# A two-layer hybrid block on one core: third weight chunk in halves, first gather bank by bank, hidden transposes placed inside the next chunk, picked rows in three buffers

### What does this kernel compute?

```python
def swiglu(x, w_gate, w_up, w_down):
    return (jax.nn.silu(x @ w_gate) * (x @ w_up)) @ w_down
...
    logits = (xt @ router_w).astype(jnp.float32) + router_b.astype(jnp.float32)
    top_logit, top_e = lax.top_k(logits, TOP_K)
    gate = jax.nn.softmax(top_logit, axis=-1)
...
    for l in range(DEPTH):
        h = rmsnorm(x, attn_norm_g[l])
        x = x + hybrid_mixer(h, w_in[l], b_in[l], ...)
        h = rmsnorm(x, ffn_norm_g[l])
        if l % 2 == 0:
            x = x + swiglu(h, ffn_w_gate[j], ffn_w_up[j], ffn_w_down[j])
        else:
            x = x + moe_swiglu(h, router_w[j], router_b[j], moe_w_gate[j], moe_w_up[j], moe_w_down[j])
    return rmsnorm(x, final_norm_g)
```

### Which lines change?

Four things are changed; shapes, arithmetic and the amount of data stay the same.

- The third chunk of the first layer gets a semaphore for the first half of its load, and is rounded, subtracted and used by halves: TensorE begins on its first two k-tiles (first row tile) once those are split.
- The gather of expert 0 by selection matmuls goes bank by bank (hi part and lo part of a bank together) instead of all hi parts and then all lo parts.
- The transposes of hidden slice i-1 (for i from 2) stand in the middle of the first chunk of `gu` i instead of behind `dn` i-2. Slice 0 stays behind the first chunk of `gu` 1, and the last slice behind `dn` 9. ScalarE's and VectorE's splits of the transposed slice move with it. On VectorE three weight splits per expert (at `gu` 0, `gu` 10 and `dn` 9) are placed behind the small operation of that step; before, one was (at `gu` 0, not for expert 0).
- The picked rows go to three buffers (two of them the halves of `xs`, free by then) with a semaphore each, so that three indirect DMAs start without waiting for an addition; the additions stand at `dn` 4, 5, 6 and 8 instead of 5, 6, 7 and 8. The DMAs also wait for the gather transposes of the last pair of experts.

```diff
--- before.py
+++ after.py
@@ -134,7 +134,9 @@
...
     def next_hidden(kind, i, c):
-        return i + 1 if kind == "dn" and i + 1 < NF else 0 if (kind, i, c) == ("gu", 1, 0) else None
+        if (kind, c) == ("gu", 0) and i:
+            return i - 1
+        return NF - 1 if (kind, i) == ("dn", NF - 2) else None
@@ -312,6 +314,10 @@
...
+        def picked(j):
+
+            return prow[:, :] if j == 2 else xs[:, j % 2 if j < 2 else 0, :]
+
         def sel(t, x):
@@ -392,6 +398,7 @@
...
         piece_in = [sem(f"first_piece_in{i}") for i in range(len(PIECES))]
+        half_in = sem("third_chunk_first_half_in")
         h0_hi = sem("first_h_hi_ready")
@@ -404,7 +411,7 @@
...
         picks_ready = sem("row_numbers_ready")
-        rows_in = sem("picked_rows_in")
+        rows_in = [sem(f"picked_rows_in{i}") for i in range(2 * NT)]
         rows_added = sem("picked_rows_added")
@@ -491,7 +498,8 @@
...
                     c = slice(h * CK // 2, (h + 1) * CK // 2)
-                    sp.dma_start(slot_raw(g, False)[:, c], dense_d[g, h]).then_inc(raw_in[g % RM], 16)
+                    sp.dma_start(slot_raw(g, False)[:, c], dense_d[g, h])\
+                        .then_inc(half_in if (g, h) == (RM - 1, 0) else raw_in[g % RM], 16)
@@ -653,14 +661,16 @@
...
                 pool.dma_start(y_rows[e * P:(e + 1) * P, :], yrow[:, :]).then_inc(y_out, 16)
+            b, k = FILL[(0, E - 2), "gather", 3]
+            pool.wait_ge(full[b], k + 1)
             pool.wait_ge(zero_in, 16)
...
             for j in range(2 * NT):
-                if j:
-                    pool.wait_ge(rows_added, j)
-                pool.indirect_dma_start(out=prow[:, :], out_offset=None, in_=y_rows,
+                if j == 3:
+                    pool.wait_ge(rows_added, 1)
+                pool.indirect_dma_start(out=picked(j), out_offset=None, in_=y_rows,
                                         in_offset=bass.IndirectOffsetOnAxis(ap=row_u[:, j:j + 1], axis=0))\
-                    .then_inc(rows_in, 16)
+                    .then_inc(rows_in[j], 16)
@@ -718,7 +728,10 @@
...
                         await_drained(l, left, i)
-                pe.wait_ge(lo_ready, n + 1)
+                if n == RM - 1:
+                    pe.wait_ge(piece_lo, KT - 1)
+                else:
+                    pe.wait_ge(lo_ready, n + 1)
                 if name in FEATURE_MAJOR:
@@ -746,6 +759,8 @@
...
                             k = 4 * c + kk
+                            if (n, t, kk) == (RM - 1, 0, 2):
+                                pe.wait_ge(lo_ready, n + 1)
                             for pa, (a, r) in enumerate(for_3):
@@ -1154,12 +1169,9 @@
...
                     part(q, 0)
-                    if not first:
-                        part(q, 1)
-                if first:
-                    for q in range(4):
+                    if first:
                         pe.wait_ge(xl_ready, NT * (q // 2 + 1))
-                        part(q, 1)
+                    part(q, 1)
@@ -1202,6 +1214,8 @@
...
                             k = 4 * c + kk
+                            if kk == 2 and c == 0 and i > 1:
+                                rows_hidden_T(l, x, i - 1)
                             for pa, (a, r) in enumerate(for_3):
@@ -1229,7 +1243,7 @@
...
                     ih = next_hidden(kind, i, c)
-                    if ih is not None and (e, ih) != (E - 1, NF - 1):
+                    if ih == 0 or ih == NF - 1 and e < E - 1:
                         rows_hidden_T(l, x, ih)
@@ -1280,7 +1294,16 @@
...
                     g = nsplit[0]
-                    act.wait_ge(raw_in[g % RM], 32 * (g // RM + (g % RM > 1)))
+                    if g == RM - 1:
+                        c = slice(0, CK // 2)
+                        act.wait_ge(half_in, 16)
+                        copy(w_hi[:, g, c], slot_raw(g, False)[:, c]).then_inc(piece_hi, 1)
+                        c = slice(CK // 2, CK)
+                        act.wait_ge(raw_in[g], 16)
+                        copy(w_hi[:, g, c], slot_raw(g, False)[:, c]).then_inc(hi_ready, 1)
+                        nsplit[0] += 1
+                        continue
+                    act.wait_ge(raw_in[g % RM], 32 * (g // RM + (g % RM > 1)) - 16 * (g % RM == RM - 1))
                     if g >= RS:
@@ -1652,6 +1675,15 @@
...
                     g = nsplit[0]
+                    if g == RM - 1:
+                        c = slice(0, CK // 2)
+                        dve.wait_ge(piece_hi, KT - 1)
+                        tt(w_lo[:, g, c], slot_raw(g, False)[:, c], w_hi[:, g, c], ALU.subtract).then_inc(piece_lo, 1)
+                        c = slice(CK // 2, CK)
+                        dve.wait_ge(hi_ready, g + 1)
+                        tt(w_lo[:, g, c], slot_raw(g, False)[:, c], w_hi[:, g, c], ALU.subtract).then_inc(lo_ready, 1)
+                        nsplit[0] += 1
+                        continue
                     dve.wait_ge(hi_ready, g + 1)
@@ -2140,11 +2172,11 @@
...
-                dve.wait_ge(rows_in, 16 * (j + 1))
+                dve.wait_ge(rows_in[j], 16)
                 if j:
...
                 r = xt[:, j // 2, :]
-                stt(r, prow[:, :], row_gate[:, j:j + 1], r, ALU.mult, ALU.add).then_inc(rows_added, 1)
+                stt(r, picked(j), row_gate[:, j:j + 1], r, ALU.mult, ALU.add).then_inc(rows_added, 1)
@@ -2212,7 +2244,8 @@
...
                         many = dve.value_load(cnt_i[0:1, 0:1], min_val=0, max_val=T)
-                    late_split = e > 0 and (kind, i, c) == ("gu", 0, 1)
+                    last_hidden = (kind, i) == ("dn", NF - 2)
+                    late_split = (kind, c) == ("gu", 1) and i in (0, NF - 1) or last_hidden
                     if ends_pair(e, kind, i):
@@ -2231,7 +2264,8 @@
...
                         if late_split:
-                            split_moe(pas, m + 3)
+                            if m + 3 < NM:
+                                split_moe(pas, m + 3)
                         if e and i == 1 and not by_rows(pas, e - 1):
@@ -2244,12 +2278,14 @@
...
                            yT_hi[:, r, 0:P], ALU.subtract).then_inc(drained[b], 1)
+                    if last_hidden and m + 3 < NM:
+                        split_moe(pas, m + 3)
                     if pas == 0 and (e, kind, i) == (0, "dn", 4):
...
                         gates_of_picks()
-                    if pas == 0 and (e, kind) == (E - 1, "dn") and i in (5, 6, 7, 8):
-                        add_picked(i - 5)
+                    if pas == 0 and (e, kind) == (E - 1, "dn") and i in (4, 5, 6, 8):
+                        add_picked((4, 5, 6, 8).index(i))
                     if (kind, i) == ("dn", 2) and not by_rows(pas, e):
```

### What did one profiled run look like?

How to read it: one execution, slowest core, us unless ns; L and a number is a source line. 1 busy time by engine, 2 the same in 40 slices (tenths; PEclk the granted TensorE clock), 3 DMA queues, 4 the chain that set the end, 5 groups by cost and what they waited for, 6 DMA issues and landing times.

```text
span 1513.1 us, 18975 instructions
## 1 busy us (share of the span) xinstructions
PE 1489.0 (98%) x7373; PEld 1239.7 (82%) x7373; DVE 1209.0 (80%) x1173; ACT 957.2 (63%) x907; POOL 60.1 (4%) x93
## 2 busy tenths in 40 slices
PE   9999999999999999999899999999999999999996
PEld 7898888888888898888788787888888888888885
DVE  6787976654556697976789899988889889889886
ACT  6357634544435357634787777777777777877774
POOL 2000000000000000001002000000000000000002
PEclk9999999999999999999999999999999999999998
DMA  8454555455545554556799999999999999999991
GB/s 337 182 178 144 201 180 182 176 193 195 185 177 197 181 187 148 189 190 256 296 370 401 410 405 363 391 373 383 379 367 388 386 378 370 350 390 380 380 375 58
DMA packets 117872, 426.31 MB, mean 282 GB/s; under 512 B 13392, under 2 KB 13568, under 8 KB 117776
## 3 DMA queue, kind: packets, MB, share of 16 engines
q1 hardware_dynamic: 111024, 402.44, 70.3%
q0 software_dynamic: 6464, 22.25, 4.2%
q10 hardware_dynamic: 288, 0.34, 0.1%
HBM read 415.01 MB, written 9.97 MB: 281 GB/s over the span
## 4 chain that ended last, share of the span: by engine, by line
PE 85%; DVE 5%; ACT 5%; issue 2%; DMA 1%; SPq 0%; DVEq 0%; ACTq 0%
PE ps L1206 29%; PE ps L750 17%; PE ps L1217 14%; PE ps L1049 8%; PE ps L740 4%; PE ps L1026 4%; PE ps L729 4%; DVE w_lo L1656 2%; PE ps L1184 1%; ACT w_hi L1286 1%; DVE w_lo L1795 1%; ACT hT_hi L1546 1%; DMA late<-dense_dram 1%; DMA prow<-y_rows,bias 1%; PE ps L708 1%
## 5 line engine op out<-in xcount | busy, mean ns | idle before, releaser
L1656 DVE TENSOR_TENSOR w_lo<-raw_m,w_hi 128x2048 fp32r<-128x2048 f32 x113 | 258.1, 2289 | 120.0 <-ACT w_hi L1286 120.0
L1286 ACT CAST w_hi<-raw_m 128x2048 fp32r<-128x2048 f32 x113 | 214.7, 1907 | 129.1 <-PE ps L750 59.2
L1795 DVE TENSOR_TENSOR w_lo<-raw_m,w_hi 128x2048 fp32r<-128x2048 f32 x99 | 226.5, 2291 | 24.4 <-ACT w_hi L1359 24.3
L1795 DVE TENSOR_TENSOR w_lo<-late,w_hi 128x2048 fp32r<-128x2048 f32 x99 | 226.4, 2290 | 22.4 <-ACT w_hi L1359 22.1
L1206 PE MATMUL ps<-w_hi,hT_hi 128*128 128x512 f32 x532 | 213.8, 402 | 1.3 <-DVE hT_lo L2184 1.3
L1206 PE MATMUL ps<-w_hi,hT_lo 128*128 128x512 f32 x532 | 208.8, 392 | 0.0
L1206 PE MATMUL ps<-w_lo,hT_hi 128*128 128x512 f32 x532 | 208.4, 392 | 0.0
L1359 ACT CAST w_hi<-raw_m 128x2048 fp32r<-128x2048 f32 x99 | 189.4, 1914 | 24.1 <-PE ps L1206 17.6
L1359 ACT CAST w_hi<-late 128x2048 fp32r<-128x2048 f32 x99 | 189.5, 1915 | 19.9 <-PE ps L1206 19.4
L750 PE MATMUL ps<-w_hi,hT_hi 128*128 128x512 f32 x464 | 183.5, 395 | 1.8 <-DVE w_lo L1656 1.8
L750 PE MATMUL ps<-w_hi,hT_lo 128*128 128x512 f32 x464 | 181.1, 390 | 0.0
(11 more groups left out here) (378 smaller groups left out, 2633.4 us busy)
## 6 DMA issues: line engine op xcount, KB each, us to landing
late<-experts_dram SPq DMA_DIRECT2D x330, 512.0 KB, 5.7
raw_m<-dense_dram SPq DMA_DIRECT2D x226, 512.0 KB, 4.0
raw_m<-experts_dram SPq DMA_DIRECT2D x198, 512.0 KB, 5.8
bias<-b_in_dram POOLq DMA_DIRECT2D x26, 256.0 KB, 5.0
y_rows<-yrow POOLq DMA_DIRECT2D x7, 512.0 KB, 7.3
x_rows<-prow POOLq DMA_DIRECT2D x6, 512.0 KB, 8.0
late<-x_rows POOLq DMA_DIRECT2D x6, 512.0 KB, 7.6
late<-dense_dram SPq DMA_DIRECT2D x4, 512.0 KB, 11.0
```

What stands on the lines that cost most here:

```text
L1286: copy(w_hi[:, g % RS, :], slot_raw(g, False)).then_inc(hi_ready, 1)
L1656: tt(w_lo[:, g % RS, :], slot_raw(g, False), w_hi[:, g % RS, :], ALU.subtract)\
L1795: tt(lo_slot(m), slot_raw(m, True), hi_slot(m), ALU.subtract).then_inc(lo_ready, 1)
```

### How fast was the old version?

| | us |
|---|---|
| median of three runs (lowest, highest) | 1513.99 (1512.26, 1519.23) |
| profiled execution, its own time | 1515.32 |
| its span in the profile | 1513.1 |
| TensorE matmul (PE) busy | 1489.0 (98%) |
| VectorE (DVE) busy | 1209.0 (80%) |
| ScalarE (ACT) busy | 957.2 (63%) |
| GpSimd (POOL) busy | 60.1 (4%) |
| DMA over the span | 282 GB/s mean |
| granted TensorE clock, mean | 0.997 |
| two `gu` chunks of the last expert, in the chain (`PE ps L1206 x24`) | 5.47 |

### What happened to the run time?

New time over old: 0.9957, so close to no change.

The changed kernel takes 1508.47 us (median; before 1513.99 us). The ratio is 0.9957, 95% interval 0.9946 to 0.9968: a gain of 5.5 us, 0.43% (0.32 to 0.54%), sure in its sign. One of the seven executions after took 2718.89 us at a mean granted clock of 0.759, for which no cause is known; the ratio is of the other six.

The account below looks back on a forecast made before the run. TensorE's matmuls, busy 1489.0 of 1513.1 us, were taken as the bound, with about 13.2 us of waits for VectorE winnable. Terms summed to 11, less about one for new waits, leaving 10: 1504.0 us, range 1500.0 to 1511.0.

Parts of the forecast that it names:

- for the hidden product: Disturbed slices and the last expert: five TensorE waits for VectorE's hidden product, together about 5 of 5.7 us won.
- for the last slice: Each expert's last hidden slice: its split goes ahead of a weight split, winning about 3 of 4.1 us.
- The likeliest case: Whole kernel: faster by over 0.5%, chance 0.63; within 0.5% had 0.31, slower 0.06.
- Start, forecast 1.8 + 1.2 us: Before expert 0: the third chunk's halves give about 1.8 us, the gather by banks about 1.2.
- Expert 0's first wait: First slice's wait for the hidden product goes, its product no longer behind a weight split; within the about 5 us.
- The risk: Transposed slice's low part misses its 0.5 to 0.9 us margin in about 70 slices by 0.25 us: 17 us lost.

### Why was the prediction right in its direction and too high in its gain?

The forecast was 1504.0 us (10 us less), range 1500 to 1511; the measured time is 1508.47 us, 5.5 us less. It lies in the range, but the sum was nearly twice the gain: two of its terms, for the hidden product and for the last slice, were too large by some 3 and 2 us, and only the width of the range covers that. The likeliest case was named as a gain over 0.5%, and the measured 0.43% stays under that.

**Main cause.** TensorE bounds the kernel, its matmul time is unchanged (1489.0 against 1488.3 us), and the gain is waits won back, most of it outside the moved transposes. The full change without the moved transposes and late splits took 1509.89 us against 1514.43, 4.5 us less; the transposes and late splits alone took 1514.37 us, ratio 0.9994 (0.9985 to 1.0004). In the traces the moved transposes and late splits win 1.1 us over the experts 0 to 6 (672.13 us with them in the full change, 673.27 without) and cost 0.65 us in the last expert (83.21 against 82.56). The picked rows in three buffers, with their additions moved, alone gave 2.7 us (ratio 0.9983, 0.9974 to 0.9993), since VectorE no longer stands still (2.28 us) for a DMA that could start only after the addition before it, and TensorE doesn't wait 2.56 us behind it. The start of the kernel and the first gather give the rest: expert 0's first product begins at 739.4 us by the mean of four traces with both, at 742.2 by the mean of three with neither (a fourth had its clock at half on the way). Neither was run alone.

**Start, forecast 1.8 + 1.2 us.** The gather bank by bank gave about what was thought, 1.5 us in the pair of traces (from the third chunk to expert 0: 723.47 us before, 721.92 after) and 1.3 by the means of all traces (721.92, 721.95, 722.23 and 722.60 with it; 723.47, 723.47 and 723.57 in three without it; the fourth had its clock at half on the way). But where it was made without the moved transposes and late splits, 0.5 us was given back at once in expert 0's first wait (0.99 us lost before, 1.49 then). The third chunk's 1.8 us was read from one trace, in which the wait was longer than usual. In the four traces without the halves the chunk's first product began at 19.04, 18.41, 18.65 and 18.54 us, in the four with them at 17.38, 17.69, 17.09 and 16.94: 1.4 us by the means.

**The step that failed: "together about 5 of 5.7 us" of the waits for the hidden product.** Nearly all of them were thought to go. Only one, the last, went for good, and as forecast by the picked rows that VectorE no longer waits for, not by the slack of the later transposes. With the transposes and late splits alone, the last expert's wait stayed as 2.19 us, now for the transposed slice's low part. In the full change the same happened to the waits that stood at 869 us (1.73 us lost before, 1.91 after) and 912 us (0.33, then 0.52). Both the hidden product and the low part come from VectorE, in program order. When its queue is late as a whole, giving more time to one of its operations lets TensorE run six matmuls further and wait for the next. What makes it late was shown in two places. Ahead of 858.9 us ScalarE's two table loads kept VectorE idle for 3.34 us; with the full change and without these loads (the gates' Exp computed as Silu) the long wait was gone and the kernel took 1506.34 us. In the last expert it was the picked rows' DMA. What causes the wait at 912 us stays open. The Trainium skill, page "ScalarE: Activation LUTs", section "What ACT_TABLE_LOAD costs", states about 1283 ns for a load itself; the trace agrees, with 1.28 us for each of the two. It adds about 1380 ns of drain for a switch to another set, of which the trace shows none: the next activation begins 1.30 us after the start of each load (855.35 behind 854.05, 856.87 behind 855.57), and the measurement decides.

**Expert 0's first wait, forecast to go "because its product no longer stands behind a weight split".** The product did go ahead (ended at 746.8 us). But the split put behind it, and the next one, then stood ahead of the low part, which ended at 751.5 us, so 0.99 us lost became 1.04. Two effects make this net: with the transposes and late splits alone the loss fell to 0.5 us, and TensorE's earlier arrival by the gather gave 0.5 back. With the full change and the low part moved ahead of the second split the wait was gone and the kernel took 1507.42 us. The order of the queue, not its capacity, set this one; the prediction looked at the one operation moved and not at the next that TensorE asks for.

**The last slice, forecast 3 of 4.1 us.** All ten waits for the low part were put down to the last slice; only the three long ones are its own. Of each kind one, in the kernel before:

```profile
1122.37 0.19 PEld L1217 LDWEIGHTS ps<-w_hi,yT_hi 128*128 128x128 f32 x1 [0.97 <-DVE yT_lo L2245]
...
1133.84 0.19 PEld L1217 LDWEIGHTS ps<-w_hi,yT_hi 128*128 128x128 f32 x1 [0.45 <-DVE yT_lo L2245]
```

The long ones stand ahead of `dn` 10 of experts 1, 3 and 5 and lost 0.70 us each, 2.1 us in all. The seven short ones (0.2 us lost each) stand ahead of `dn` 0 of experts 1 to 7 and belong to slice 0, which nothing in the change reaches; they stayed as they were. Taking 0.2 us off each idle figure, where about 0.27 is right, made 3.5 us of real loss look like 4.1. The three long ones went, by the late splits: with the transposes moved and the splits left in place they stayed at 0.70. But with the weight split placed behind the hidden product of `gu` 10, VectorE comes later to the low parts of the next expert's gathered rows, and at three places where TensorE had not waited it now loses 0.35 us. The fourth of the eight operations in the first line (after) ends at 1116.27 us, and the weight load of the next expert's first `gu` chunk, which must wait for these four, begins behind it (read from the trace, not tested by a run of its own):

```profile
1114.62 3.22 DVE L2216 SCALAR_TENSOR_TENSOR hT_lo<-ps,cols,hT_hi 128x256 fp32r<-128x256 f32 x8
1116.35 0.19 PEld L1220 LDWEIGHTS ps<-w_hi_x,hT_hi 128*128 128x128 f32 x1 [0.32 <-issue]
```

From the first product of `dn` 9 to that of `dn` 10 it was 6.52, 6.52 and 6.51 us before and is 6.12, 6.16 and 6.15 after: 1.1 us won in place of 3.

**The risk, a low part missed in every slice (1521 us).** It didn't come: an undisturbed slice has no wait, and the low part in the trace after (1042.80 to 1043.22 us, transposes at 1039.76) is ready 0.86 us ahead of its `dn` chunk (1044.08), within the 0.5 to 0.9 us forecast. The margin is thin all the same: in the last expert, behind each addition of picked rows, waits of 0.51, 0.16, 0.33 and 0.35 us appeared that weren't there with the old places, and the stretch from the last expert's first `dn` to the scatter took 83.21 us against 82.59 with the three buffers alone.

**What the prediction had no term for: the clock.** In the trace before, the 2.56 us wait is followed by eight matmuls at about half the granted clock (0.51 in that stretch, the 1.2 GHz level), which cost about 1.5 us more. That is part of why the traces differ by 6.5 us and the medians by 5.5. The fall isn't in every execution, and which ones have one inside the work can be told only roughly, by the mean clock of each run. Of 30 executions of the kernel before, 16 had a mean of 0.998 (median 1513.7 us) and 14 less (1516.5 us). Against 1513.7 the full change's five at 0.998 (1508.25 us, another session) gain 5.5 us, the six without the moved transposes and late splits (1509.8 us) 3.9 us and the three buffers' eight (1511.6 us) 2.1 us, close to the 2.28 us of VectorE's standstill. That the wait brings the fall is likely, not shown: where 1.7 to 1.9 us were lost at 862 to 869 us no trace has one, nor has the kernel with the transposes alone behind 1.64 us lost in the last expert, and in one kernel the fall came at 150 us, in a stretch that has no such wait.

### What carries over to other kernels?

Where one engine works through a queue for the bounding engine, a wait names only the operation that was asked for first; look back along that engine's queue for the idle time that made it late (a DMA, another engine's table load), and remove that. Moving the point of demand pays only if everything the same engine owes next is in time as well; putting the small urgent operation ahead of a large one that isn't needed for several steps pays directly. A single stall of 2.3 us was worth more than seven of 0.2 us together, so read each wait by the distance of the starts around it, less the distance at the same place without the wait, and not by the idle time in total; and look up which operation each wait of a group belongs to before pricing the group.

### What did the runs show of the hardware?

- The granted clock fell to half inside the work in three of eight traces: twice for about 3.4 us behind a 2.2 to 2.6 us wait in the last expert (1.5 us lost), once for about 6.7 us from 149 us on, in and behind a row of 64-wide matmuls (3.1 us lost), in a stretch where the seven other traces had 1.00. Matmuls of 512 columns then began 0.427 us apart instead of 0.227 us. The Trainium skill, page "TensorE: Matmul & The Clock Gate", Part 1, gives two clocks, 1.2 and 2.4 GHz, and 426.7 ns between starts at the lower one for 512 columns; the trace agrees. At the upper one it gives 215.7 ns where these fp32r matmuls took 0.227 us; here the measurement decides.
- Two transposes of 128 x 128 cost TensorE the same at a chunk's end and between two products inside it. From the product ahead of them to the second one behind them it was 0.69 us before (1040.95 to 1041.64) and 0.68 after (1039.52 to 1040.20), against 0.45 for two plain steps, and the period of an undisturbed slice stayed 8.41 us (1049.60 to 1058.01 before, 1048.17 to 1056.58 after).
